# Identity matmuls on TensorE ahead of eleven waits of a hybrid encoder layer

### Which function is being tuned?

```python
p   = x @ w_in
o_a = rwkv7(p[:, :C_RWKV])             # 8 heads x 64, chunks of 64
o_b = diff_attention(p[:, C_RWKV:])    # 4 heads
h1  = LN1(alpha * x  + concat(o_a, o_b) @ w_out)
h2  = LN2(alpha * h1 + memory_attention(h1, mem))
y   = LN3(alpha * h2 + moe(h2))        # top-1 of 4 groups, then top-2 of its 8 experts
```

### What does the change do?

A helper issues n matmuls of the identity with itself, without any semaphore, into a region of PSUM that nobody reads before it is written again. It is called ahead of eleven waits:

```diff
+def keep_busy(nc, ident, n, out):
+    for _ in range(n):
+        nc.tensor.matmul(out, ident[:], ident[:], start=True, stop=True)
...
             def lora(t, u):
+                if first(t):
+                    keep_busy(nc, ident, 30, ps[:, 2, 0:P])
                 pe.wait_ge(lora_in, t + 1)
...
             def norms(t):
+                if first(t):
+                    keep_busy(nc, ident, 8, ps[:, 2, 0:P])
                 pe.wait_ge(kk_sq, t + 1)
...
             def spread_norms(t):
+                if first(t):
+                    keep_busy(nc, ident, 14, ps[:, 2, 0:P])
                 pe.wait_ge(rn_ready, t + 1)
...
             def turn_output(t):
                 o = os_[:, t % 2]
+                if t == PT:
+                    keep_busy(nc, ident, 16, ps[:, 1, 0:P])
                 pe.wait_ge(o_fin, t + 1)
...
             def solve(t, u, sample):
+                if first(t):
+                    keep_busy(nc, ident, 22, ps[:, 2, 0:P])
                 pe.wait_ge(ch_ready, t + 1)
...
                     def products(q):
                         g = q % 2
+                        if q >= 2:
+                            keep_busy(nc, ident, 9, ps[:, 3, 2 * P:3 * P])
                         pe.wait_ge(exq, q + 1)
...
                     def states(q):
                         g = q % 2
+                        if q == 3:
+                            keep_busy(nc, ident, 9, ps[:, 3, 2 * P:3 * P])
                         pe.wait_ge(ab_used, q + 1)
...
             def turn_h1(f):
+                if f == 0:
+                    keep_busy(nc, ident, 10, pT[:, 0:P])
                 pe.wait_ge(h_in[f % 2], 16 * (f // 2) + 16)
...
             def rank(t):
+                if t >= PT - 1:
+                    keep_busy(nc, ident, 16 if t == PT - 1 else 12, pT[:, 0:P])
                 pe.wait_ge(hots, t + 1)
...
-def route(nc, ch_, rt, w, w_got, kept, ln3_in, io):
+def route(nc, ident, ch_, rt, w, w_got, kept, ln3_in, io):
...
         def _(pe):
+            keep_busy(nc, ident, 44, pt[:, 0:P])
             pe.wait_ge(hot, 1)
...
+            keep_busy(nc, ident, 40, pT[:, 0, 0:P])
             for u in range(2):
                 for z in range(2):
                     turn(0, u, z)
```

More of the change, by code:

```diff
@@ L2754, in program @@
             w_got = [moe.enter_context(nc.semaphore(f"{n}_in_0")) for n in ("w1_w3", "w2")]
-            route(nc, ch_, rt, w, w_got, kept, ln3_in, io)
+            route(nc, ident, ch_, rt, w, w_got, kept, ln3_in, io)
             experts(nc, ident, rt, w, w_got, kept, ln3_in, pool_dmas, io["h2"], io["y_rows"], io)
```

### Where does the old version spend its time?

One profiled execution on the slowest core, in us unless ns is written; L12 is line 12 of the kernel. 1 busy time (PEld: TensorE's weight loads), 2 busy tenths in 40 slices (PEclk: granted clock), 3 DMA queues, 4 the chain that ended last, 5 costly groups with the idle time before them and its releaser, 6 DMA issues. The chain is left out here.

```text
span 2498.2 us, 45336 instructions
## 1 busy us (share of the span) xinstructions
PE 2237.4 (90%) x18952; PEld 1676.1 (67%) x18952; DVE 784.3 (31%) x1922; ACT 602.9 (24%) x1524; POOL 233.1 (9%) x433
## 2 busy tenths in 40 slices
PE   7999999995888888889989999985999999999990
PEld 4666666754877777434477677655878787887870
DVE  1030303033787886433101232343111111111115
ACT  1242424244655554000012132211110101111011
POOL 5000000000212121000000000003011111111110
PEclk9999999996999999889999999986999999999995
DMA  6212121112101002061251222117999999999964
GB/s 189 62 52 79 41 68 61 48 38 70 33 18 33 18 18 72 1 244 76 101 213 60 76 87 75 47 47 261 324 345 320 339 319 345 341 322 340 323 212 164
DMA packets 201939, 367.28 MB, mean 147 GB/s; under 512 B 10833, under 2 KB 92881, under 8 KB 201554
## 3 DMA queue, kind: packets, MB, share of 16 engines
q1 hardware_dynamic: 192306, 330.81, 37.1%
q0 software_dynamic: 9504, 34.61, 5.3%
HBM read 313.36 MB, written 52.04 MB: 146 GB/s over the span
## 5 line engine op out<-in xcount | busy, mean ns | idle before, releaser
L2470 PEld LDWEIGHTS pH<-gathered_T,moe_w 128*128 128x128 f32 x4096 | 459.8, 192 | 7.3 <-issue 7.2
L2470 PE MATMUL pH<-gathered_T,moe_w 128*128 128x128 f32 x4096 | 460.1, 275 | 0.0
L482 PE MATMUL ps_proj<-xT_then_mem_wq,w_block 128*128 128x384 f32 x672 | 237.5, 509 | 17.1 <-DMA xT_then_mem_wq<-in_xT_ 10.5
L2480 PE MATMUL pY<-moe_w,hidden_T 128*128 128x512 f32 x512 | 230.3, 592 | 0.0
L482 PEld LDWEIGHTS ps_proj<-xT_then_mem_wq,w_block 128*128 128x128 f32 x672 | 130.7, 200 | 104.9 <-issue 21.6
L2526 DVE TENSOR_TENSOR sigmoid<-sigmoid,pH 128x512 f32<-128x512 f32 x32 | 22.0, 688 | 448.0 <-ACT sigmoid L2514 448.0
L2480 PEld LDWEIGHTS pY<-moe_w,hidden_T 128*128 128x128 f32 x512 | 92.3, 190 | 91.8 <-issue 91.8
L1886 PE MATMUL pS<-h_T,xT_then_mem_wq 128*128 128x128 f32 x1152 | 132.8, 278 | 10.6 <-ACT h_T L2010 10.6
L1886 PEld LDWEIGHTS pS<-h_T,xT_then_mem_wq 128*128 128x128 f32 x1152 | 131.1, 194 | 12.9 <-ACT h_T L2010 12.9
L326 DVE CUSTOM_DVE_ANT_0 scores<-psS,bias_prompt 128x128 f32<-128x128 f32 (+7 forms) x64 | 45.9, 755 | 279.4 <-PE psS L538 277.9
L2514 ACT ACTIVATE sigmoid<-pH 128x512 f32<-128x512 f32 x32 | 19.1, 597 | 469.0 <-PE pH L2470 469.0
(11 more groups left out here) (448 smaller groups left out, 3168.4 us busy)
## 6 DMA issues: line engine op xcount, KB each, us to landing
moe_w<-in_moe_w SPq DMA_DIRECT2D x96, 2048.0 KB, 13.8
mixT<-in_cache_mem_kT SPq DMA_DIRECT2D x8, 1024.0 KB, 6.4
cache_mem_v<-in_cache_mem_v SPq DMA_DIRECT2D x8, 1024.0 KB, 5.2
pa_tile<-pa_rows SPq DMA_DIRECT2D x8, 903.0 KB, 6.0
w_block<-in_w_in SPq DMA_DIRECT2D x14, 512.0 KB, 4.2
w_head<-in_w_in SPq DMA_DIRECT2D x12, 512.0 KB, 5.8
h<-h_rows SPq DMA_DIRECT2D x10, 512.0 KB, 3.3
xT_then_mem_wq<-in_xT_ SPq DMA_DIRECT2D x3, 1536.0 KB, 9.5
```

Source lines behind the costliest of these rows:

```text
L482: mm = nc.tensor.matmul(psP[:, 0:CH], w[:, b, k, :], xT[:, k, CH * q:CH * q + CH], start=k == 0, stop=k == KT - 1)
L2470: mm = nc.tensor.matmul(pH[:, u, z, P * n:P * n + P], w[:, u, k, P * n:P * n + P], xT[:, u, k, :], start=k == 0, stop=k == KT - 1)
L2480: mm = nc.tensor.matmul(pY[:, z, :], hT[:, u, k, :], w2[:, u, k, HALF * z:HALF * z + HALF], start=k == 0, stop=k == 3)
```

### What were the times without the change?

| | |
|---|---|
| time, median of 3 runs | 2493.84 us (2486.48 to 2495.1) |
| the profiled execution: its time, its span | 2499.96 us, 2498.2 us |
| TensorE (PE) busy | 2237.4 us, 90% of the span |
| mean granted TensorE clock | 0.951 |
| wait of the first `lora` (L1255, on ScalarE) | 11.3 us |
| wait of the first gram matmuls of `solve` (L1353) | 6.2 us |
| wait of the first `turn_h1` (L1869, on a DMA) | 4.8 us |
| waits of the last two `rank` (L1910, L1907, on VectorE) | 5.4 us, 3.8 us |
| wait of the slot table's matmuls (L2268) | 12.4 us |
| longest wait of the experts' first transposes (L2459, on a DMA) | 11.5 us |

### What did the forecast say?

TensorE was taken to bound most of the span, busy 90% at full clock. Site terms of about 16 to 17 us, less 4 us, left 12 to 13 us (0.5%), giving 2481 us, range 2471 to 2491 us.

### Faster or slower?

The edit hardly moved the run time (-0.38%).

The changed kernel takes 2482.94 us (median of 11 runs, 2477.64 to 2487.94), the kernel before in the same comparison 2492.48 us (11 runs, 2486.48 to 2497.59). The ratio is 0.9962, with a 95% interval of 0.9949 to 0.9975: 9.5 us less, by the interval 6.2 to 12.7 us (0.0025 and 0.0051 of 2492.48). The two profiled executions lie 16.2 us apart in their spans (2498.2 and 2482.0 us), 7 us more than the medians.

What follows compares the result with a forecast made beforehand.

Steps and rivals of the forecast that it cites:

- The first tile: Scan's first tile: 10.8 us of TensorE work at clock 0.50 would run at 1.00, regaining 5.4 us.
- some 7 us: Ahead of the first lora: thirty identities at about 0.25 us each need this much of its 11.3 us wait.
- The sample tile: Sample tile's products, partly at a lower clock before, would run at full clock, regaining an estimated 2.5 us.
- The output projection: Beginning of the output projection: 4.0 us of work at clock 0.50 would run at 1.00, regaining 2.0 us.
- The router's end: Last router logits would regain 1.65 us, the transposes and ranks ahead of them about as much.
- The memory stage and the experts: First memory queries would regain an estimated 2.5 us, the experts' first transposes about 1 us.
- The 4 us taken off: Deduction for waits remaining after the 44 and 40 identities, where the clock can fall, and the slot table's wait for GpSimd.
- its way to the slower side: Identities outlast their waits: a quarter of their 59 us on the path, nothing regained, about 2509 us; slower by over 0.5%: 0.04.

### Why was the prediction right in the time and wrong in its terms?

The time was forecast at 2481 us in a range of 2471 to 2491, and 2482.94 us was measured. Faster by over 0.5% had a chance of 0.50, within 0.5% one of 0.46; it came out at 0.38%, inside 0.5%. Of 12 to 13 us forecast 9.5 us came. That the sum came so near is in part luck: most of its terms missed, as told below, and the 4 us that were taken off made up for a part of it that came at other places.

**The main cause.** The kernel became 9.5 us faster because short matmuls behind waits, on which the other engines wait in turn, now run at a granted clock of 1.00 instead of 0.50. This is shown at the places of the change themselves: the norm matmuls of the scan's first tile went from 2.05 to 1.13 us, the transposes at the router's end from 1.95 to 1.07 us. Between the first and the last state matmuls of the sample tile 36.7 us lay before and 32.1 us after, and 32.1 us in every kernel that kept the three bursts of nine identities there, alone or with others. With empty instructions in place of the identities the clock in the first tile stayed at 0.50 and the kernel took 2493.85 us in its one run, beside a median of 2490.24 us for the kernel before: what helps is work in the array, and not merely instructions in the stream.

The Trainium skill, "TensorE: Matmul & The Clock Gate", Part 1, names the same two levels, 1.2 GHz by default and 2.4 GHz released by activity; the trace agrees, with 0.50 in four windows of the first tile before and 1.00 in the same windows after.

**The first tile: 5.4 us were forecast, 2.6 us came.** The size of what the clock can bring was right (5.3 us, see below); the step that failed is that the thirty identities need "some 7 us" of an 11.3 us wait. It missed twice. An identity matmul is two records, not one, and was priced by transposes, which are one (eight in 1.97 us): ten took 4.63 us at half the clock ahead of the memory stage, so 0.46 us each and not 0.25. And TensorE is not free from the beginning of the idle time: the profile before names only the last wait, and the wait for GpSimd's masks took the first 4.73 us, so 6.5 us were left. The burst took 9.17 us and pushed the real matmuls from 600.37 to 602.95 us. With 17 identities they began at 600.67 us at the full clock, and the tile took 35.98 us against 38.66 us in the change and 41.24 us before: 5.3 us of gain, of which 2.7 us were given back.

**The sample tile: 2.5 us were estimated, 4.6 us came.** The term was too small: 36.68 - 32.10 us between the first and the last states, the largest part of the gain by the stretches. Where no identities stood there, the stretch took 35.4 to 36.7 us, so 3.3 to 4.6 us are due to them; with these bursts alone the time fell by 1.9 us, in an interval from a loss of 1.0 to a gain of 4.5 us, so that the time doesn't settle the size.

**The output projection: 2.0 us were forecast, nothing came.** The window at its beginning still shows 0.50. The clock was up for the four transposes ahead of it (1.11 us before, 0.65 us after), but TensorE then waits another 4.1 us at the border of the stages and the clock falls in it, so the projection is 12 us earlier and no faster. The stretch from there to the end of the key and value projection is 0.24 us longer than before. The step that failed took the clock to stay up over a wait that the burst doesn't cover.

**The router's end: about 3.3 us were forecast, 1.9 us came.** The ranks and transposes ran faster, but the last logits still took 3.60 us. They came behind what was left of two waits, 1.76 us ahead of the ranks and 1.25 us ahead of the logits: the granted clock was still 1.00 from 1670 to 1672 us, 0.93 in the next 2 us and 0.50 after that, in spite of the sixteen identities that ended at 1669.3 us.

**The memory stage and the experts: 2.5 and about 1 us were forecast, nothing came.** Both bursts ended after their data was there, and here too TensorE was not free from the beginning: GpSimd's tables took the first 3.1 us of the memory stage's 4.8 us, so that 1.7 us were left, and the border of the stages 2.4 us of the experts' 11.5 us. At the memory stage, the ten took 4.63 us at half the clock and the stretch is 0.7 us longer than before; the 1.8 us that the queries behind it ran faster are given back. At the experts the forty took 11.70 us, and the transposes come 19.2 us after the slot matmuls, before 18.0 us. With 28 identities they came after 16.8 us, but then TensorE waited 2.2 us for the second gather, and from the slot matmuls to the end the kernel took 787.9 us, against 787.1 us in the change, 786.1 us in one and 786.3 us in another kernel without this burst but with the slot table's, and 787.7 us before. The second transposes, which need the second gather, began 20.4 us after the slot matmuls before, 20.5 us in the change, 20.1 us with 28 identities and 19.3 us with none: filling the first wait didn't bring them forward. With only the lora, memory and experts bursts the kernel was slower than before, by a ratio of 1.0012 (1.0002 to 1.0022).

**The 4 us taken off** were argued from waits that remain, and from the slot table's dependence on GpSimd. The slot table gained: its matmuls took 5.24 us instead of 6.45, the 44 identities fit their wait, and of the wait 1.2 us remained, over which the clock stayed up; behind the forty nothing remained. What was lost lies elsewhere, as the next sum shows: 6.4 us in bursts that outlast a wait, which the forecast had only as its way to the slower side, and 3.6 us in waits that remain, but at the output projection and the router's end. In sum the forecast counted 16.7 us and left 12 to 13. The first tile came out 2.8 us short, the projection 2.2, the router 1.4, the memory stage 3.2, the slot table and the experts together 0.4; the sample tile gave 2.1 us more: 8.8 us (16.7 - 10.0 + 2.1).

**What one profile can't tell.** 16.2 us lie between the two spans, 9.5 us between the medians: the profiled execution of before lay 7.5 us above the median of its kernel, that of after 0.8 us above its own. In two long stretches that the change doesn't touch the profile of after is 2.6 and 3.1 us shorter; over eight profiles these same stretches vary from 366.9 to 372.9 and from 389.4 to 393.9 us. In the second, the clock was at 0.50 for 13.7 us in six of these profiles, and for 6.8 us (the change) and 3.4 us (the lora, memory and experts bursts alone) in the other two. These two are the kernels that have ten identities ahead of the memory stage, so that some of it may come with this burst; no run takes that apart, and the second of them was no faster in its twelve runs than the kernel before. Whether the 3.1 us are chance stays open; the sum of 8.8 us counts neither them nor the 2.6 us.

The Trainium skill, "TensorE: Matmul & The Clock Gate", Part 1, says that the number of matmuls that run before the full clock is granted is "run-variable" for the same kernel. The runs agree in that the share of work at the full clock varied: with the lora, memory and experts bursts left out, the mean granted clock lay between 0.962 and 0.970 in twelve runs of one kernel, and the run at 0.970 took 2471.26 us, those at 0.962 to 0.963 2488.7 to 2489.1 us.

### What carries over to other kernels?

Filling a wait paid where the matmuls behind it are short and on the path, and where the filler ended with the wait and not after it. Count the room for it from the time at which TensorE is really free, after every earlier wait, and price the filler by its own operation at the clock that it will meet. A clock that is brought back can be lost in the next unfilled wait: the 4.1 us at the border of the output projection took it away, while behind a wait of 2.2 us in the sample tile it was still up (eight matmuls in 1.02 us, before 1.84). Judge each site by the stretch between the same instructions in several profiles: a single pair of spans differed by 7 us more than the medians.

### What was not expected of the hardware?

The clock that the same code meets isn't fixed. The last router logits took 3.60, 3.16, 3.18 and 3.35 us in four kernels that have the same code from the memory stage's loop to there, and behind the same ten identities, which filled 4.63 us or 2.50 us, the first transposes of the memory stage took 1.70 us or 1.04 us. The room that a wait gives, counted in fillers, is thus not fixed either.
